# A two-layer hybrid transformer step: the output projection in two 512-column halves, and the residual adds of the expert mix on GpSimd

## Chip, cores and metric

One NeuronCore of a Trainium2 chip runs the whole program in one launch. The metric is the device time of one execution in microseconds (us), as the median of several; lower is better. The engines are TensorE (PE, with its weight loads PEld), VectorE (DVE), ScalarE (ACT), GpSimd (POOL) and SyncE (SP), which here only issues DMAs.

## The reference, cut to what matters

640 tokens (128 context, 512 latent) of width 1024 in float32 go through two layers. Each layer has a mixing half (three mixers, merged by gates, then one output projection) and a mixture of experts.

```
y  = sum_n(gates_n * proj_n) @ w_out            # merged (640 x 1024) @ w_out (1024 x 1024)
x  = x + gt1 * rmsnorm(y, g_post_mix)
h  = rmsnorm(x, g_pre_ffn) * (1 + sc2) + sh2
y  = hier_moe(h, ...)                           # top-2 of 4 experts inside the top-1 of 4 groups
x  = x + gt2 * rmsnorm(y, g_post_ffn)           # the next layer's input
```

## The kernel before

The activations stay in SBUF, 128 tokens to a tile, TT = 5 tiles. Each engine runs its own program, and semaphores join them. TensorE works through a fixed list of jobs (`plan_jobs`), each of which takes one of three PSUM pairs in turn.

Weights come through a ring of six units of SBUF, each 2048 float32 per partition (1 MB). `plan_chunks` lists every load: its key, its first unit, how many units it takes, and the job after which the units are free again. SP walks this list in order. Ahead of each load it waits (L610) until TensorE has finished the jobs that used these units, and then issues one DMA (L615). A load that takes two units waits for whatever held either of them.

Around the change the ring looks like this. The last of the six merge groups (g = 5) has its two gate chunks in units 0 and 1, its branch chunk in 2 (with a split copy in 3). Group 4's branch chunk and its copy were in 4 and 5. `w_out` is loaded into units 4, 5, 0, 1: in the kernel before as four chunks ("out", 0..3) of 256 columns, one unit each. Each is released by the job ("y", 4). Chunk 2 can be loaded when the gate jobs that read unit 0 are done, chunk 3 when the very last gate job, ("gate", *LAST), is done. After that job TensorE still does the last branch job, and ScalarE issues a load of the residual (`x2`, 2.5 MB, L899, also behind ("gate", *LAST)) and then six broadcasts of modulation rows (512 KB each, L903 to L908, behind `merged`) on its own DMA queue. The next load on SP's queue is ("mod", 6), 2 MB.

TensorE waits for `merged` (all eight merged channel tiles written by VectorE), then computes the five output tiles ("y", t): `out_tile` goes over four column quarters with eight products (128x128 by 128x256) each. For t = 0 it waits for each quarter's load just ahead of that quarter. Each float32 product shows as two MATMUL instructions in the profile. y 0 and y 1 follow each other; from there on y tiles alternate with transposes and router products in the order of `TAIL`.

The experts' results lie in DRAM (`expert_out`). At the end of a layer GpSimd issues ten gathers (two for each tile, L1561), and then only waits for them, resets its DMA state (L1566) and reports. For each tile t ScalarE scales the first pick (`first_gated`, L968), VectorE adds the second times its gate (`mix`, L1455), ScalarE squares and sums (L975), VectorE and ScalarE take the inverse root (`inverse_root`, L1294 and L1296; `root`, L919), VectorE multiplies by it and by the gain row (L1464, signals `normed`), and VectorE adds that to `x2` (L1467, signals `added`, for the last tile `x2_new`). `mix(t + 1)` stands ahead of tile t's inverse root. ScalarE has squares of the new `x2` to take as well (`token_squares`, L678), each after `added` of its tile. SP stores the tiles (L662). When all four compute engines have reported (`layer_done`), SP clears the semaphores and the next layer starts.

Of the kernel before, what the change touches and what calls it, by code (L numbers as in the profile page):

```python
# [7 lines left out]
ALU = mybir.AluOpType  # L8
# [5 lines left out]
P = 128  # L14
D = 1024
KD = D // P
N_CTX, N_LAT = 128, 512
T = N_CTX + N_LAT
TT = T // P
# [41 lines left out]
NUNIT = 6  # L61
# [93 lines left out]
def plan_chunks():  # L155

    win = {kind: HALF_OF[((kind,), 1)] for kind in ("nk", "nv", "nq", "u")}
    chunks = [((kind,), 2 * i % NUNIT, 2, ("parts", win[kind])) for i, kind in enumerate(("nk", "nv", "nq", "u"))]
    chunks += [(("low", 0), 2, 2, ("low", TT - 1)), (("low", 1), 4, 2, ("low", TT - 1))]
    chunks += [(("mod", 0), 0, 2, ("mod", 0)), (("mod", 1), 2, 2, ("mod", 1))]  # L160
    chunks += [(("ukv",), 4, 2, ("kn", NM - 1)), (("uq",), 0, 2, ("qm", NH - 1))]
    chunks += [(("mod", n), at, 2, ("mod", n)) for n, at in ((2, 2), (3, 4), (4, 0), (5, 2))]
    for g, (c, n) in enumerate(GROUPS):
        u = group_unit(g)
        chunks += [(("gate", c, n, a), u + a, 1, ("gate", 4 * c + 2 * a + 1, n)) for a in range(2)]
        chunks.append((("branch", c, n), (u + 2) % NUNIT, 1, ("branch", 4 * c + 3, n)))
    u = group_unit(len(GROUPS))
    chunks += [(("out", i), (u + i) % NUNIT, 1, ("y", TT - 1)) for i in range(4)]
    chunks += [(("mod", n), (u + 2 * (n - N_IN) + 4) % NUNIT, 2, ("mod", n)) for n in range(N_IN, NMOD)]
    return chunks  # L170

# [15 lines left out]
def bass_hybrid_step(nc, x0, k_cache_t, v_cache, ckv_cache_t, kpe_cache_t, c_t, mod_aux, w_mod, w_in, w_pool,  # L187
# [3 lines left out]
    jobs, chunks = plan_jobs(), plan_chunks()  # L191
    PAIR_OF = {key: i % NPAIR for i, key in enumerate(jobs)}
# [3 lines left out]
    with ExitStack() as ctx:  # L196
# [17 lines left out]
        ring, ring_r = twins("ring", NUNIT * UNIT)  # L214
# [76 lines left out]
        mergedT = view(r1, 0, KD * T, k=KD)  # L291
# [5 lines left out]
        x2 = view(r1, KD * T, TT * D, t=TT)  # L297
# [28 lines left out]
        picks = [view(ysT, 2 * t * D, 2 * D, a=2) if t < 2 else view(r1, (0, 2, 10)[t - 2] * D, 2 * D, a=2) for t in range(TT)]  # L326
# [88 lines left out]
        filled = [sem(f"filled{i}") for i in range(NPAIR)]  # L415
# [20 lines left out]
        x2_new, h2_ready, h2_stored = sem("x2_new"), sem("h2_ready"), sem("h2_stored")  # L436
# [4 lines left out]
        picked = [sem(f"picked{i}") for i in range(TT)]  # L441
# [6 lines left out]
        gated, normed, added = sem("gated"), sem("normed"), sem("added")  # L448
# [4 lines left out]
        def pair_for(eng, key):  # L453

            if USE_OF[key] > 1:
                eng.wait_ge(freed[PAIR_OF[key]], USE_OF[key] - 1)
            return pair[PAIR_OF[key]]
# [23 lines left out]
        def ring_view(buf, key, k, n):  # L481

            return view(buf, UNIT_OF[key] * UNIT, k * n, k=k)
# [45 lines left out]
        def _(sp):  # L529
# [24 lines left out]
            with sp.Fori(0, DEPTH) as L:  # L554
                def src(key):

                    kind = key[0]
                    wl = w_in[ds(L, 1)].rearrange("a (k p) n -> p (a k) n", p=P)
                    if kind == "mod":
                        j, ahead = MODS[key[1]]  # L560
                        w = w_mod[ds((L + ahead) % DEPTH, 1)].rearrange("a (k p) n -> p (a k) n", p=P)
                        return w[:, :, j * 512:(j + 1) * 512]
                    if kind in ("u", "nq", "nk", "nv"):
                        c0 = {"u": U_AT, "nq": NQ_AT, "nk": NK_AT, "nv": NV_AT}[kind]
                        return wl[:, :, c0:c0 + 512]
                    if kind == "low":
                        c0 = LOW_AT + key[1] * (LOW // 2)
                        return wl[:, :, c0:c0 + LOW // 2]
                    if kind == "ukv":
                        return w_ukv[ds(L, 1)].rearrange("a (k p) n -> p (a k) n", p=P)  # L570
                    if kind == "uq":
                        return w_uq[ds(L, 1)].rearrange("a (k p) n -> p (a k) n", p=P)
                    if kind == "gate":
                        c0 = G_AT + key[2] * D + key[1] * 512 + key[3] * 256
                        return wl[:, :, c0:c0 + 256]
                    if kind == "branch":
                        w = w_branch[ds(L, 1)].rearrange("a n (k p) d -> p (a n k) d", p=P)
                        return w[:, 4 * key[2]:4 * key[2] + 4, key[1] * 512:(key[1] + 1) * 512]
                    w = w_out[ds(L, 1)].rearrange("a (k p) n -> p (a k) n", p=P)
                    return w[:, :, key[1] * 256:(key[1] + 1) * 256]  # L580

                def zero_spare_blocks():

# [21 lines left out]
                for key, _, _, _ in chunks:  # L605
# [8 lines left out]
                    k, n = s.shape[1], s.shape[2]  # L614
# [379 lines left out]
        def _(dve):  # L994
            V = nc.vector
# [16 lines left out]
            with dve.Fori(0, DEPTH) as L:  # L1012
# [71 lines left out]
                for a in range(2):  # L1084
                    for t in range(TT):
                        ps = await_job(dve, ("nv", a, t))
# [6 lines left out]
                for m in range(NM):  # L1093
                    ps = await_job(dve, ("u", m))
# [17 lines left out]
                for t in range(TT):  # L1112
# [9 lines left out]
                    last = V.tensor_scalar(tm[:, QL:QL + KVL], tm[:, QL:QL + KVL], rstd2[:, 2 * t + 1:2 * t + 2],  # L1122
                                           None, ALU.mult)
                    if t:
# [8 lines left out]
                        last = V.tensor_tensor(kp, kp, rot, ALU.add)  # L1133
# [118 lines left out]
                for h in range(NH):  # L1252
                    ps = await_job(dve, ("qm", h))
# [18 lines left out]
                for i, (m, n) in enumerate(MERGE):  # L1272
                    ps = await_job(dve, ("branch", m, n))
# [94 lines left out]
                ps = await_job(dve, ("cnt", 0))  # L1368
# [14 lines left out]
                for t in range(TT):  # L1383
                    last = V.scalar_tensor_tensor(out=slots[:, t, :], in0=blk_start, scalar=float(BLOCK),
                                                  in1=slots[:, t, :], op0=ALU.mult, op1=ALU.add)
# [31 lines left out]
                ps = await_job(dve, ("list", 0))  # L1417
# [41 lines left out]
                for t in range(TT):  # L1459
                    a = picks[t][:, 0, :]  # L1460
                    if t + 1 < TT:
                        mix(t + 1)
                    inverse_root(t, 2 * TT + t + 1)
                    V.scalar_tensor_tensor(out=a, in0=a, scalar=rstd[:, t:t + 1], in1=gb2[:, min(t, 1), :],  # L1464
                                           op0=ALU.mult, op1=ALU.mult).then_inc(normed, 1)
                    dve.wait_ge(normed, t + 1)
                    V.tensor_tensor(x2[:, t, :], x2[:, t, :], a, ALU.add).then_inc(added if t < TT - 1 else x2_new, 1)  # L1467

                dve.wait_ge(x2_new, TT + 1)
                dve.sem_inc(layer_done, 1)  # L1470
                dve.wait_ge(go["dve"], 1)
# [4 lines left out]
        def _(pool):  # L1476
            G = nc.gpsimd
            pool.wait_ge(consts_in, 16)
            pool.wait_ge(tables_in, 16 * ROWS)
            with pool.Fori(0, DEPTH) as L:  # L1480
# [35 lines left out]
                for g, w in enumerate(POOL_W):  # L1516
                    u = u_pad[:, g, :]
# [40 lines left out]
                for t in range(TT):  # L1558
                    for k in range(2):
                        i = k * TT + t  # L1560
                        pool.indirect_dma_start(picks[t][:, k, :], None, expert_out,  # L1561
                                                bass.IndirectOffsetOnAxis(ap=slot_ids[:, i:i + 1], axis=0))\
                            .then_inc(picked[t], 16)
                for t in range(TT):
                    pool.wait_ge(picked[t], 32)
                pool.dma_reset()  # L1566
                pool.sem_inc(layer_done, 1)
                pool.wait_ge(go["pool"], 1)
# [4 lines left out]
        def _(pe):  # L1573
            pe.wait_ge(cv_ready, 1)
            pe.wait_ge(consts_in, 16)
            for i in range(4):
                pe.wait_ge(pro_in[i], 16)
                for k in range(KD):
                    for j in range(MT):
                        last = nc.tensor.matmul(pair[i // 2][32 * j:32 * j + 2, (i % 2) * 512:(i % 2) * 512 + MW], cvec[:, k, :],  # L1580
                                                pro_w[i][:, k, j * MW:(j + 1) * MW], start=k == 0, stop=k == KD - 1,
                                                skip_group_check=True)
                last.then_inc(pro_filled, 1)
            pe.wait_ge(pro_rows, 4 * MT)
            with pe.Fori(0, DEPTH) as L:
                def chunk(key, k, n):

                    await_landed(pe, key)
                    return ring_view(ring, key, k, n)

                def mm(out, lhsT, rhs, first, last):
                    return nc.tensor.matmul(out, lhsT, rhs, start=first, stop=last, skip_group_check=True)  # L1592
# [33 lines left out]
                def tokens(key, parts, kt, lhs, t):  # L1626

                    ps = pair_for(pe, key)
                    for w, a, n in parts:
                        for k in range(kt):  # L1630
                            last = mm(ps[:, a:a + n], lhs[:, k, t * P:(t + 1) * P], w[:, k, :], k == 0, k == kt - 1)
                    last.then_inc(filled[PAIR_OF[key]], 1)
# [23 lines left out]
                for a in range(2):  # L1656
                    pe.wait_ge(parts_ready, 3 + a)
                    for t in range(TT):
                        ps = pair_for(pe, ("nv", a, t))
# [198 lines left out]
                for i, (m, n) in enumerate(MERGE):  # L1858
# [6 lines left out]
                    if i == POOL_AT:  # L1865
                        pool_products()
                pe.wait_ge(merged, KD)
                def out_tile(t):
                    ps = pair_for(pe, ("y", t))
                    for i in range(4):  # L1870
                        w = chunk(("out", i), KD, 256) if t == 0 else ring_view(ring, ("out", i), KD, 256)
                        for k in range(KD):
                            last = mm(ps[:, i * 256:(i + 1) * 256], mergedT[:, k, t * P:(t + 1) * P], w[:, k, :], k == 0, k == KD - 1)
                    last.then_inc(filled[PAIR_OF[("y", t)]], 1)

                def tail_turn(t):
                    pe.wait_ge(h2_ready, t + 1)
# [177 lines left out]
```

## Time and profile before

| | us |
|---|---|
| median of 3 runs | 2141.65 (2141.54, 2141.65, 2149.69) |
| the profiled execution | 2149.69, span 2147.9 |
| PE busy | 1905.1 (89% of the span) |
| PEld busy | 1590.1 (74%) |
| DVE busy | 775.7 (36%) |
| ACT busy | 564.6 (26%) |
| POOL busy | 168.0 (8%) |
| mean granted TensorE clock | 0.949 of full speed |

The span runs from the first to the last instruction of the profiled execution. The layer loop runs twice, so each stage is there twice, some 1062 us apart. The output projection starts at 720.7 us and at 1783.1 us; the mix of the experts' results is at 1073 to 1106 us and at 2112 to 2147 us.

### The profile page before, as it was taken

To read this page: it belongs to the slowest core of one execution; us is meant where nothing else is said; L and a number is where in the kernel's file an instruction comes from. 1 tells how busy PE (TensorE), PEld (TensorE's weight loads), DVE (VectorE), ACT (ScalarE), POOL (GpSimd) and SP (SyncE) were. 2 spreads that over 40 slices of the span, in tenths; PEclk is the share of its full clock that TensorE was granted. 3 is DMA by queue.
4 is the path that set the end of the run, shared out by engine and by line. 5 is a ranking of instruction groups with operands and counts; after the bars stand their busy time and mean duration, and the time that the engine had idled before them with its cause. 6 is when DMAs were issued, how large, how long until landed. Compare 5 with 4: busy or idle time off the path is not lost.

```text
span 2147.9 us, 30625 instructions
## 1 busy us (share of the span) xinstructions
PE 1905.1 (89%) x12556; PEld 1590.1 (74%) x12556; DVE 775.7 (36%) x1426; ACT 564.6 (26%) x909; POOL 168.0 (8%) x192
## 2 busy tenths in 40 slices
PE   3799898999999996999818998989999999979992
PEld 1698555779999884888708975556899998748881
DVE  1421556753222235111062226477423222341113
ACT  1311251652121120111152103526422111201113
POOL 0201510000000000011020033100000000000101
PEclk8799999999999997999958999999999999989996
DMA  9413352211132418999692123121113214389995
GB/s 338 149 62 82 121 168 79 99 59 60 60 99 74 171 70 309 347 351 361 236 312 84 50 63 140 40 79 60 60 60 99 74 64 177 132 299 359 355 342 206
DMA packets 197424, 340.94 MB, mean 159 GB/s; under 512 B 9948, under 2 KB 121964, under 8 KB 196972
## 3 DMA queue, kind: packets, MB, share of 16 engines
q1 hardware_dynamic: 167804, 266.16, 36.0%
q10 hardware_dynamic: 21728, 44.83, 5.9%
q0 software_dynamic: 7776, 28.32, 3.7%
q8 instruction: 85, 1.39, 0.3%
q14 instruction: 31, 0.25, 0.0%
HBM read 309.50 MB, written 41.30 MB: 163 GB/s over the span
## 4 chain that ended last, share of the span: by engine, by line
PE 79%; DVE 8%; DMA 5%; ACT 3%; issue 3%; SPq 1%; ACTq 1%; POOL 1%; POOLq 0%; DVEq 0%
PE pair L1592 70%; PE opair L1592 5%; PE pair L1638 3%; DVE mid L1178 1%; DMA ring<-in_w_mod 1%; DMA r<-mod_rows 1%; DMA r<-h_rows,ids 1%; DVE r L1434 1%; ACT r L959 1%; DVE mid L1190 1%; SPq L533 1%; ACT ysT_r L742 1%; ACTq L735 0%; DMA ysT<-in_mod_aux 0%; DVE mid L1307 0%
## 5 line engine op out<-in xcount | busy, mean ns | idle before, releaser
L1592 PEld LDWEIGHTS pair<-r,ring 128*128 128x128 f32 x2176 | 252.7, 195 | 18.7 <-issue 15.3
L1592 PE MATMUL pair<-r,ring 128*128 128x128 f32 x2176 | 253.2, 278 | 2.6 <-DVE r L1430 2.6
L1592 PE MATMUL pair<-hT_r,mid_r 128*128 128x320 f32 x768 | 237.3, 309 | 0.0
L1592 PE MATMUL pair<-r_r,ring_r 128*128 128x320 f32 x832 | 211.8, 309 | 2.2 <-DVE ring_r L1051 2.2
L1592 PE MATMUL pair<-ring,r 128*128 128x256 f32 (+1 forms) x776 | 204.7, 422 | 6.7 <-DVE r L1280 3.6
L1638 PE MATMUL pair<-cst,mid 128*128 128x128 f32 (+1 forms) x668 | 107.4, 300 | 113.6 <-DVE mid L1070 80.9
L1638 PEld LDWEIGHTS pair<-cst,mid 128*128 128x128 f32 (+1 forms) x668 | 82.0, 152 | 158.4 <-DVE mid L1070 85.0
L1592 PEld LDWEIGHTS pair<-ring,r 128*128 128x128 f32 x776 | 146.6, 191 | 53.2 <-issue 24.4
L1592 PE MATMUL pair<-ysT_r,mid_r 128*128 128x256 f32 (+1 forms) x768 | 170.5, 313 | 17.2 <-issue 17.2
L1592 PE MATMUL pair<-mid_r 128*128 128x320 f32 x576 | 178.9, 311 | 1.6 <-issue 1.6
L1592 PE MATMUL pair<-r_r,mid_r 128*128 128x256 f32 (+2 forms) x576 | 179.3, 311 | 0.0
L1592 PE MATMUL pair<-mid_r,ring_r 128*128 128x320 f32 x576 | 178.0, 309 | 0.0
L1592 PEld LDWEIGHTS pair<-r_r,ring_r 128*128 128x128 f32 x832 | 145.7, 188 | 2.8 <-DVE ring_r L1051 2.8
L1592 PEld LDWEIGHTS pair<-ysT_r,mid_r 128*128 128x128 f32 x768 | 131.9, 194 | 18.0 <-issue 18.0
L1592 PEld LDWEIGHTS pair<-hT_r,mid_r 128*128 128x128 f32 x768 | 144.2, 188 | 0.5 <-issue 0.5
L1276 DVE TENSOR_TENSOR r<-pair,r 128x640 f32<-128x640 f32 x48 | 39.5, 823 | 274.8 <-PE pair L1592 274.8
L1434 DVE TENSOR_TENSOR r<-r,pair 128x256 f32<-128x256 f32 x34 | 14.3, 421 | 343.4 <-ACT r L959 343.4
L1592 PE MATMUL pair<-r 96*128 96x320 f32 (+4 forms) x512 | 122.3, 431 | 6.4 <-issue 6.4
L881 ACT ACTIVATE r<-pair 128x640 f32<-128x640 f32 x48 | 33.8, 703 | 297.5 <-PE pair L1592 297.5
L1550 POOL COPY ids<-src_ids 128x1 uint32 x34 | 6.2, 184 | 1348.3 <-DVE src_ids L1418 529.2
L1592 PEld LDWEIGHTS pair<-r_r,mid_r 128*128 128x128 f32 x576 | 110.5, 192 | 0.0
L1592 PEld LDWEIGHTS pair<-mid_r 128*128 128x128 f32 x576 | 108.1, 188 | 3.0 <-issue 2.6
(247 smaller groups left out, 2919.1 us busy)
## 6 DMA issues: line engine op xcount, KB each, us to landing
ring<-in_w_mod SPq DMA_DIRECT2D x27, 2048.0 KB, 9.5
ring<-in_w_gate SPq DMA_DIRECT2D x34, 1024.0 KB, 7.0
ring<-in_w_up SPq DMA_DIRECT2D x34, 1024.0 KB, 12.2
ring<-in_w_down SPq DMA_DIRECT2D x34, 1024.0 KB, 10.9
ring<-in_w_in SPq DMA_DIRECT2D x24, 1024.0 KB, 7.3
expert_out<-r ACTq DMA_DIRECT2D x34, 512.0 KB, 7.4
ring<-in_w_in SPq DMA_DIRECT2D x8, 2048.0 KB, 13.6
ring<-in_w_branch SPq DMA_DIRECT2D x12, 1024.0 KB, 5.1
```

Source lines behind the costliest of these rows:

```text
L533: sp.dma_start(pro_w[i], w_mod[0, :, i * 512:(i + 1) * 512].rearrange("(k p) n -> p k n", p=P)).then_inc(pro_in[i], 16)
L742: ins = nc.scalar.copy(out, rows)
L881: nc.scalar.activation(sig[:, i % 2, :], ps[:, MID:MID + T], ACT.Sigmoid)\
L959: nc.scalar.activation(sil[:, s, :], pair[1][:, s * 512:s * 512 + FF], ACT.Silu).then_inc(sil_ready, 1)
L1178: V.tensor_tensor_reduce(by_columns(na_probs[i % 3][:, a * w:(a + 1) * w]), by_columns(ps[:, a * 512:a * 512 + w]), bias, -1.0, MOST, ALU. ...
L1190: ins = V.tensor_scalar(own, own, na_inv[i % 2][:, a:a + 1], None, ALU.mult)
L1276: ins = V.tensor_tensor(mergedT[:, m, :] if first else sig[:, i % 2, :], ps[:, MID:MID + T], sig[:, i % 2, :], ALU.mult)
L1434: V.tensor_tensor(hid[:, s, :], sil[:, s, :], pair[1][:, s * 512 + FF:s * 512 + 2 * FF], ALU.mult)\
L1550: G.tensor_copy(src_id[s], src_ids[:, ds(it * 2 + s, 1)]).then_inc(id_ready, 1)
L1592: return nc.tensor.matmul(out, lhsT, rhs, start=first, stop=last, skip_group_check=True)
L1638: last = nc.tensor.transpose(ps[0:s.shape[1], a:a + P], s, ident)
```

## The change

`w_out` is loaded in two chunks of 512 columns and two units each instead of four of 256 columns and one unit. `out_tile` uses the general helper `tokens`, with two halves of eight products (128x128 by 128x512). The two loads are waited for where `wa` and `wb` are defined, ahead of the first output tile. The adds to `x2` of tiles 0 to 3 at the end of a layer move from VectorE to GpSimd, behind its gathers; VectorE keeps that of tile 4.

```diff
     u = group_unit(len(GROUPS))
-    chunks += [(("out", i), (u + i) % NUNIT, 1, ("y", TT - 1)) for i in range(4)]
+    chunks += [(("out", i), (u + 2 * i) % NUNIT, 2, ("y", TT - 1)) for i in range(2)]
...
                     w = w_out[ds(L, 1)].rearrange("a (k p) n -> p (a k) n", p=P)
-                    return w[:, :, key[1] * 256:(key[1] + 1) * 256]
+                    return w[:, :, key[1] * 512:(key[1] + 1) * 512]
...
                                            op0=ALU.mult, op1=ALU.mult).then_inc(normed, 1)
-                    dve.wait_ge(normed, t + 1)
-                    V.tensor_tensor(x2[:, t, :], x2[:, t, :], a, ALU.add).then_inc(added if t < TT - 1 else x2_new, 1)
-
+
+                dve.wait_ge(normed, TT)
+                V.tensor_tensor(x2[:, TT - 1, :], x2[:, TT - 1, :], a, ALU.add).then_inc(x2_new, 1)
...
-                for t in range(TT):
+                for t in range(TT - 1):
                     pool.wait_ge(picked[t], 32)
+                    pool.wait_ge(normed, t + 1)
+                    G.tensor_tensor(x2[:, t, :], x2[:, t, :], picks[t][:, 0, :], ALU.add).then_inc(added, 1)
+                pool.wait_ge(added, TT - 1)
+                pool.wait_ge(picked[TT - 1], 32)
                 pool.dma_reset()
...
                 pe.wait_ge(merged, KD)
+                wa, wb = chunk(("out", 0), KD, 512), chunk(("out", 1), KD, 512)
                 def out_tile(t):
-                    ps = pair_for(pe, ("y", t))
-                    for i in range(4):
-                        w = chunk(("out", i), KD, 256) if t == 0 else ring_view(ring, ("out", i), KD, 256)
-                        for k in range(KD):
-                            last = mm(ps[:, i * 256:(i + 1) * 256], mergedT[:, k, t * P:(t + 1) * P], w[:, k, :], k == 0, k == KD - 1)
-                    last.then_inc(filled[PAIR_OF[("y", t)]], 1)
+                    tokens(("y", t), [(wa, 0, 512), (wb, 512, 512)], KD, mergedT, t)
```

## Rows read from the trace of the kernel before

**Rows 1.** The chain that ended last, in order of time: start, us, what.

```profile
467.94 250.99 PE pair L1592 x1696
720.70 27.89 PE pair L1592 x128
749.46 13.83 PE pair L1592 x64
```

**Rows 2.** Timeline of PE around the first y tiles: start, us, instruction, count.

```profile
718.61 0.31 PE L1592 MATMUL pair<-u_sb_r,ring_r 128*128 128x320 f32 x1
720.70 27.89 PE L1592 MATMUL pair<-ring,r 128*128 128x256 f32 x128 [1.77 <-DVE r L1280]
749.30 13.98 PE L1592 MATMUL pair<-ring,r 128*128 128x256 f32 x64
763.12 1.86 PE L1592 MATMUL pair<-router_sb,mid 128*128 128x20 f32 x16
...
1783.09 27.89 PE L1592 MATMUL pair<-ring,r 128*128 128x256 f32 x128 [1.78 <-DVE r L1280]
```

**Rows 3.** Timelines of SP's and ACT's queues: the issues around the last gate.

```profile
676.85 1.00 SPq L615 DMA_DIRECT2D ring<-in_w_out  x2
...
694.45 0.37 SPq L615 DMA_DIRECT2D ring<-in_w_out  x1
...
715.57 0.37 SPq L615 DMA_DIRECT2D ring<-in_w_out  x1
...
715.50 0.48 ACTq L899 DMA_DIRECT2D r<-out_x_res  x1
...
1777.96 0.37 SPq L615 DMA_DIRECT2D ring<-in_w_out  x1
```

**Rows 4.** DMA issues from 715.5 to 716 us, then two of the whole span.

```profile
r<-out_x_res ACTq DMA_DIRECT2D x1, 2560.0 KB, 11.7
ring<-in_w_out SPq DMA_DIRECT2D x1, 1024.0 KB, 12.1
...
ring<-in_w_mod SPq DMA_DIRECT2D x27, 2048.0 KB, 9.5
...
ring<-in_w_branch SPq DMA_DIRECT2D x12, 1024.0 KB, 5.1
```

**Rows 5.** DMA queues from 717 to 719, 719 to 727, 729 to 737 us: packets, MB.

```profile
q1 hardware_dynamic: 375, 0.38, 55.0%
q10 hardware_dynamic: 66, 0.27, 39.5%
...
q10 hardware_dynamic: 639, 2.55, 79.4%
q1 hardware_dynamic: 638, 0.65, 23.3%
...
q10 hardware_dynamic: 540, 1.97, 63.6%
q1 hardware_dynamic: 540, 1.11, 38.2%
```

**Rows 6.** Windows, PE only: window, length, PE busy (count), granted clock, DMA share, GB/s.

```profile
1068.00:1071.00 3.00, 0.46 (x2) 1.00 0.16 66
1071.00:1073.00 2.00, 0.00 (x0) 0.53 0.41 164
1138.00:1142.00 4.00, 3.66 (x17) 0.50 0.11 16
1142.00:1143.00 1.00, 1.00 (x7) 0.61 0.89 219
1143.00:1145.00 2.00, 2.00 (x15) 1.00 1.03 394
```

**Rows 7.** Weight loads of 512-column products (the experts' down product), and the MATMULs.

```profile
1064.76 3.70 PE L1592 MATMUL opair<-ring,r 128*128 128x512 f32 x8 [0.93 <-DVE r L1434]
1065.30 0.19 PEld L1592 LDWEIGHTS opair<-ring,r 128*128 128x128 f32 x1 [0.24 <-issue]
...
1067.44 0.19 PEld L1592 LDWEIGHTS opair<-ring,r 128*128 128x128 f32 x1 [0.24 <-issue]
```

**Rows 8.** Timeline of the mix of the second layer, tiles 0, 1 and 4.

```profile
2123.76 1.98 POOL L1561 DMA_INDIRECT r<-expert_out,ids  x1 [0.30 <-issue]
...
2126.39 1.28 DVE L1464 SCALAR_TENSOR_TENSOR ysT<-ysT,small,hT 128x1024 f32<-128x1024 f32 x1
2127.11 1.04 ACT L975 ACTIVATE ysT<-ysT 128x1024 f32<-128x1024 f32 x1
2127.71 1.22 DVE L1467 TENSOR_TENSOR r<-r,ysT 128x1024 f32<-128x1024 f32 x1
2128.86 1.28 DVE L1455 SCALAR_TENSOR_TENSOR r<-r,small 128x1024 f32<-128x1024 f32 x1
2130.66 1.28 DVE L1464 SCALAR_TENSOR_TENSOR ysT<-ysT,small,hT 128x1024 f32<-128x1024 f32 x1
...
2143.60 1.22 DVE L1467 TENSOR_TENSOR r<-r 128x1024 f32<-128x1024 f32 x1
...
2144.86 1.06 ACT L678 ACTIVATE mid<-r 128x1024 f32<-128x1024 f32 x1 [0.73 <-DVE r L1467]
```

**Rows 9.** Timelines of DVE and POOL where both work, start of layer 1.

```profile
1120.72 1.23 DVE L1070 TENSOR_TENSOR mid<-mid,r 128x1024 f32<-128x1024 f32 x1
1121.87 3.39 DVE L1068 SCALAR_TENSOR_TENSOR mid<-r,small 128x1024 f32<-128x1024 f32 x1
1125.29 2.43 DVE L1070 TENSOR_TENSOR mid<-mid,r 128x1024 f32<-128x1024 f32 x1
...
1121.11 3.07 POOL L1497 TENSOR_TENSOR r_r<-hT,ysT_r 128x1024 fp32r<-128x1024 f32 x1 [35.04 <-ACT hT L744]
1124.13 7.96 POOL L1501 TENSOR_TENSOR r_r<-hT,ysT_r 128x512 fp32r<-128x512 f32 x4
```

**Rows 10.** Two lines of POOL over the span: count, duration ns min/median/max.

```profile
L1509 POOL TENSOR_TENSOR r<-r,cst x2: 4502/4511/4520, 209.1 to 1269.9; 128x2048 f32<-128x2048 f32 x2
...
L1566 POOLq DRAIN  x2: 285/290/296, 1091.4 to 2130.2; - x2
```

## Prediction, made before the changed kernel ran

> **What bounds the kernel now.** I read the chain of waits first. Between 468 and 763 us it is TensorE alone: the merge, then the y tiles, 128 instructions for y 0 and y 1, 64 for each later tile [rows 1]. So the y tiles lie on the path that sets the end, and a wait of TensorE ahead of y 0 is paid in full, in each layer. The timeline of PE around it gives the present gap: the last branch product starts at 718.61 and takes 0.31, y 0 starts at 720.70, held by VectorE's last merge add (1.77 us) and by no load [rows 2].
>
> Next I asked what the queues do in that gap. SP issues two quarters of `w_out` at 676.85, the third at 694.45, the fourth at 715.57, just after the last gate job; ScalarE issues the 2.5 MB of `x2` at 715.50. In layer 1 the fourth goes out at 1777.96 and y 0 starts at 1783.09: the same 5.13 us as in layer 0 (720.70 - 715.57) [rows 2, 3]. The fourth quarter, 1 MB, lands 12.1 us after its issue, at 727.7, and `x2` after 11.7 [rows 4]. That is 7.0 us after y 0 has begun. It costs nothing today only because the fourth quarter is needed after three quarters of a tile: 48 of 64 instructions of 13.82 us (749.30 to 763.12 for one tile), so at 731.1 [rows 2]. The slack is 3.4 us.
>
> Why 12.1 us for 1 MB? The queue view shows it: from 719 to 727 us queue 1 (SP's) and queue 10 (ScalarE's) moved 638 and 639 packets, 0.65 and 2.55 MB. From 729 to 737, when SP's next load with 2 KB rows is at work, it is 540 and 540, 1.11 and 1.97 MB [rows 5]. The two queues take turns packet by packet, so a load is priced by its packets, not its bytes, as long as ScalarE's queue is full. That queue holds 2.5 MB of `x2` and 3 MB of rows in packets of about 4 KB (2.55 MB / 639), some 1,400 of them.
>
> **The change part by part.**
>
> *Two loads instead of four.* The first half goes out at 676.85 as before and is long there. The second takes units 0 and 1, so it waits for the last gate and goes out at 715.57, now with all its 2 MB: 8 x 128 rows of 2 KB, again 1,024 packets. Up to 719 us queue 1 moved 0.38 MB within the last 2 us [rows 5]; that and the little before it are about 0.43 MB, or 215 of the new packets. The other 809 go at the pace of the 2 KB stretch, 540 in 8 us = 67.5 per us: 12.0 us, the last at 731.0. The old load checks the method: about 400 packets by 719, 624 more at 638 / 8 = 79.8 per us, the last at 726.8, landed at 727.7, so 0.9 for the landing. The new half lands near 731.9.
>
> *The wait moves ahead of tile 0.* `wa` and `wb` are both awaited before any product of y 0. Start of y 0: 731.9 instead of 720.7, 11.2 us later. I take 11.1, as the 540 hold a short dip. Nothing else on TensorE can run meanwhile, for all later jobs stand behind the wait in its program. Behind y 0 wait ScalarE's squares, then VectorE, and through them all of the tail; nothing there has room of its own. Bounds: with the queue to itself a 2 MB load lands after 9.5 us (median of 27) [rows 4], which gives 725.1 and 4.4 us; at twice the fourth quarter's 12.1 us it would be 739.8 and 19.1 us.
>
> *The clock.* TensorE would be idle from 718.9 to 731.8. At the layer's end it stops at 1068.5 (1064.76 + 3.70) [rows 7]; the granted clock is 1.00 until 1071 and 0.50 right after. When it resumes at 1138.3, the clock is 0.50 to 1142 and 0.61 on average in the next us, then 1.00 [rows 6]. So the idle time costs the clock, and some 4.5 us of work run at 1.2 instead of 2.4 GHz: 2.2 us more. Bounds: 0, if it holds, and 2.5.
>
> *Wider products.* One tile of 64 instructions of 256 columns takes 13.82 us [rows 2]. The expert product with 512 columns has its weight loads from 1065.30 to 1067.44, five steps of 0.428 us; 32 of these are 13.70 [rows 7]. It gains 0.12 a tile, 0.6 a layer. Columns set the time either way, and the weight load (0.19) fits behind either. Bounds: no gain, and 0.6.
>
> *Four adds on GpSimd.* In the mix VectorE has three wide operations a tile: 1.28, 1.28 and 1.22 us, from one L1464 at 2126.39 to the next at 2130.66 is 4.27 [rows 8]. Without the add, and with nothing in the way, I replayed the remaining steps with their own durations and waits: the second L1464 1.15 us earlier, then ScalarE with its four operations a tile is as full as VectorE, and the last add would start 3.3 us earlier. That is the most it can give.
>
> But the rows where GpSimd and VectorE both read two SBUF tiles show a price. A VectorE operation of this kind, 1.28 us in [rows 8], takes 3.39, and one of 1.23 takes 2.43, just while GpSimd works [rows 9]. Read as turns, the times fit: GpSimd starts at 1121.11 and is held by L1070 until 1121.95; L1068, issued at 1121.87, ends at 1125.26, so it began near 1123.98 if it took its 1.28. GpSimd then held the operands for 2.03 us for 1024 columns [rows 9]; the product L1509 of 2048 columns gives 2.26 for each 1024 [rows 10]. I take 2.04, the case with the same two wide inputs; bounds 2.0 and 2.3.
>
> Now each tile needs in turn: `mix` 1.28 (it follows L1464 at once, ahead of GpSimd's wake-up), the GpSimd add 2.04, and L1464 1.28, which is ready in the middle of that add and waits. From the end of the first L1464 at 2127.67: 4 adds of 2.04, 4 L1464 and 3 mixes of 1.28, the last add of 1.22, and some 0.3 of gaps: 18.6 us, so 2146.3 against 2144.8 now (2143.60 + 1.22) [rows 8]. The cost is 1.5 us a layer instead of a gain of 3.3. ScalarE's last squares follow `x2_new` as before (2144.86), and fourth `added` comes at about 2143.6, in time for the square ahead. Ahead of GpSimd's `layer_done` the drain of 0.29 us [rows 10] now stands behind its fourth add and still ends before ScalarE's last square. The gathers are untouched: the last is issued by 2125.74 [rows 8], before the first add.
>
> The Trainium skill says the same thing more sharply (SBUF — State Buffer, "Who interferes with whom"): a VectorE instruction with two SBUF inputs and a GpSimd instruction that reads SBUF take an exclusive lock, and the loser waits for the whole of the other. The trace agrees (3.39 instead of 1.28). Were the port shared by halves instead, each add of 2.04 us would slow VectorE by about 1.0: 4.1 in all against the 3.3 that they free, so this part would cost 0.8 instead of 1.5 and the sum below would be 27.0.
>
> **Sum.** Per layer 11.1 + 2.2 - 0.6 + 1.5 = 14.2, twice 28.4 us. Against the profiled execution that is 2149.7 + 28.4 = 2178.1. That execution is 8.0 us above the median of the three, and every term is a difference within a stage, so I carry them over: 2141.65 + 28.4 = 2170.0.
>
> **Rivals.**
> 1. *GpSimd's adds are free*: the lock doesn't hold VectorE up, and the full 3.3 is gained. For it: GpSimd has nothing else to do after its gathers (2125.74), and each add has a tile's time. Against it: [rows 9]. 2 x (11.1 + 2.2 - 0.6 - 3.3) = +18.8: 2160.5.
> 2. *The second half moves as if alone* (4.4 us of stall instead of 11.1), say because 2 KB packets get a larger share. Against it: the even turns of [rows 5]. 2 x (4.4 + 2.2 - 0.6 + 1.5) = +15.0: 2156.7.
> 3. *No slower*: the second half is hidden, as its quarters were. It would have to be there 5.1 us after its issue, what a 1 MB load from `w_branch` takes [rows 4]. Then 2 x (-0.6 + 1.5) = +1.8: 2143.5. A loss below 0.5% (10.7 us) needs stall and clock together under 4.5 a layer, so a landing by about 723.0, 7.4 us after issue.
> 4. *Longer stall*: the load takes twice the old 12.1 us: 2 x (19.1 + 2.2 - 0.6 + 1.5) = +44.4: 2186.
> 5. *Faster*: hidden load and free adds, 2 x (-0.6 - 3.3) = -7.8: 2133.9, still within 0.5%.
>
> **Chances.** Half a per cent is about what a measurement of this kernel can tell from no change. Forecast 0.64, rival 1 0.14, rival 2 0.10, rival 3 0.06, rival 4 0.05, rival 5 0.01. Slower by over 0.5% are the forecast and rivals 1, 2 and 4: 0.93. Rivals 3 and 5 make 0.06 for no difference, and I leave 0.01 for faster. The range for 8 in 10 takes in the forecast and rivals 1 and 2, with the bounds of the landing (1 us either way), the clock and GpSimd's hold above it: 2156 to 2179.
>
> **What would show it.** Right: y 0 starts 16 us after the last `w_out` issue instead of 5.1, released by that DMA, with a landing of 16 us; PE's clock is 0.5 for about 4 us behind it; y tiles of 13.7 us; GpSimd adds of 2 to 3.5 us by the records, and L1464 lengthened to 2 us or more; last add 1.5 us later after the last gather. Wrong: a landing below 10 us, packets of the two queues not in equal numbers, a clock of 1.00 at y 0, or L1464 still at 1.28 us beside GpSimd's adds.

## The result and the profile after

The changed kernel takes 2178.25 us (median of four runs, 2177.26 to 2179.66); the kernel before, with one more run beside these, 2144.06. The ratio is 1.0156, interval 1.0138 to 1.0175: slower, by 34.2 us between the medians. Against the 13 executions of the kernel before that ran beside the first experiments (median 2146.17) it is 32.1 us. The chain that ended last now has a piece ahead of the y tiles that was not there [rows 1]. Chain of the kernel after (start, us, what):

```profile
716.41 18.61 DMA ring<-in_w_out
735.02 0.25 issue
735.26 30.50 PE pair L1596 x64
```

The timeline of PE after, to be laid beside [rows 2]:

```profile
735.26 30.50 PE L1596 MATMUL pair<-ring,r 128*128 128x512 f32 x64 [15.55 <-DMA ring<-in_w_out]
765.60 1.04 PE L1642 MATMUL pair<-cst,ysT 128*128 128x128 f32 x8
766.48 13.90 PE L1596 MATMUL pair<-ring,r 128*128 128x512 f32 x32
...
1813.73 21.56 PE L1596 MATMUL pair<-ring,r 128*128 128x512 f32 x43 [15.52 <-DMA ring<-in_w_out]
```

The last row is the second layer's and is cut off by its window; the whole pair of tiles there takes 30.57 us. TensorE idles 15.55 us in one layer and 15.52 in the other, where it idled 1.77. y 0 starts 18.85 us after the last `w_out` issue (735.26 - 716.41) instead of 5.13. y 0 and y 1 together take 30.50 us instead of 27.89; a later tile takes 13.90 instead of 13.98. The windows after (columns as in [rows 6]: after the count in brackets the granted clock, the DMA share and GB/s) show why the pair is longer, in the same way as at the start of a layer:

```profile
735.00:739.00 4.00, 3.74 (x5) 0.50 1.02 400
739.00:740.00 1.00, 1.00 (x3) 0.50 1.03 397
740.00:742.00 2.00, 2.00 (x5) 0.77 1.05 387
742.00:746.00 4.00, 4.00 (x11) 1.00 0.31 113
```

Now the transfer. DMA issues of the kernel after from 716 us on, against [rows 4]:

```profile
r<-out_x_res ACTq DMA_DIRECT2D x1, 2560.0 KB, 12.3
ring<-in_w_out SPq DMA_DIRECT2D x1, 2048.0 KB, 18.6
```

And the queues of the kernel after, 716 to 719 and 719 to 727 us (against [rows 5]); behind them those of the kernel before from 715.2 to 718.2, which is the same stretch after the issue:

```profile
q10 hardware_dynamic: 73, 0.30, 50.3%
q1 hardware_dynamic: 2, 0.00, 0.3%
...
q10 hardware_dynamic: 528, 2.16, 67.1%
q1 hardware_dynamic: 523, 1.07, 35.3%
```

```profile
q1 hardware_dynamic: 349, 0.36, 44.4%
q10 hardware_dynamic: 14, 0.06, 5.7%
```

From 719 to 727 us the two queues take even turns, at 65.4 packets per us each. All queues together move 404 GB/s in these 8 us, and 400 GB/s in the same stretch of the kernel before, where the turns came at 79.8 per us: with the total about the same, a turn takes longer when SP's packet holds 2 KB instead of 1 KB. But before 719 queue 1 has moved 2 packets, where the old kernel had moved 349. That is the surprise of the result, and the experiments return to it.

The mix of the second layer after, against [rows 8] (timeline, all engines):

```profile
2157.01 1.29 DVE L1464 SCALAR_TENSOR_TENSOR ysT<-ysT,small,hT 128x1024 f32<-128x1024 f32 x1
...
2158.21 1.28 DVE L1455 SCALAR_TENSOR_TENSOR r<-r,small 128x1024 f32<-128x1024 f32 x1
2158.44 3.25 POOL L1567 TENSOR_TENSOR r<-r,ysT 128x1024 f32<-128x1024 f32 x1 [2.10 <-DVE ysT L1464]
...
2160.02 2.76 DVE L1464 SCALAR_TENSOR_TENSOR ysT<-ysT,small,hT 128x1024 f32<-128x1024 f32 x1
...
2171.91 2.34 POOL L1567 TENSOR_TENSOR r<-r 128x1024 f32<-128x1024 f32 x1 [1.23 <-DVE r L1464]
...
2172.29 3.04 DVE L1464 SCALAR_TENSOR_TENSOR r<-r,small,hT 128x1024 f32<-128x1024 f32 x1
2175.36 1.22 DVE L1468 TENSOR_TENSOR r<-r 128x1024 f32<-128x1024 f32 x1
```

GpSimd's add is issued while `mix` (L1455) runs and its record lasts 3.25 us; when nothing is ahead of it (tile 3) it is 2.34. L1464 starts while the add runs and takes 2.76, or 3.04, instead of 1.28. The last add starts 18.35 us after the first L1464 (2175.36 - 2157.01), where it was 17.21 (2143.60 - 2126.39).

A layer's balance: 13.72 (start of y 0) + 2.77 (the pair at the low clock: 30.50 against 27.73 for two tiles of wide products at full clock, measured below) - 0.4 (five tiles of wide products at 0.08) + 1.14 (mix) = 17.2; twice that is 34.5 us, and 34.2 were measured. The agreement is closer than it should be. The median of the kernel before moves by 2 us with the executions that it is taken from (so 32.1 above), and the traces show that part of the loss is given back: from the start of y 0 to the experts' steady stretch (the first 10.86 us piece of the chain) it is 144.7 and 144.8 us in the two layers, where it was 143.9 and 144.4, although the y tiles alone should add 2.4. TensorE's later wait for `in_w_mod` is 3.65 and 4.27 us instead of 4.82 and 4.85; with the old loads of `w_out` it lies anywhere from 3.6 to 5.6 in the runs below, so this may be chance.

### The profile page after: what moved, and what is told of

Same layout as the page of the kernel before. It is cut to its first block, busy times and chain, and to the rows that moved or that the text cites. A ratio compares the mean times of both kernels' runs of the same rounds, so it can differ in the third digit from the quotient of the medians.

```text
span 2179.6 us, 29979 instructions
## 1 busy us (share of the span) xinstructions
PE 1911.7 (88%) x12236; PEld 1532.5 (70%) x12236; DVE 780.6 (36%) x1418; ACT 564.7 (26%) x909; POOL 191.4 (9%) x200
## 4 chain that ended last, share of the span: by engine, by line
PE 77%; DVE 10%; DMA 5%; issue 3%; ACT 3%; SPq 1%; POOL 1%; ACTq 0%; DVEq 0%; POOLq 0%
PE pair L1596 68%; PE opair L1596 5%; PE pair L1642 3%; DMA ring<-in_w_out 2%; DVE mid L1178 1%; DMA r<-mod_rows 1%; DMA ring<-in_w_up 1%; DVE r L1434 1%; ACT r L959 1%; SPq L533 1%; DVE mid L1190 1%; DMA ysT<-in_mod_aux 0%; DVE mid L1070 0%; DVE mid L1219 0%; DVE mid L1307 0%
## 5 line engine op out<-in xcount | busy, mean ns | idle before, releaser
L1596 PE MATMUL pair<-ring,r 128*128 128x512 f32 x456 | 207.8, 611 | 34.1 <-DMA ring<-in_w_out 31.1
L1596 PE MATMUL pair<-ysT_r,mid_r 128*128 128x256 f32 (+1 forms) x768 | 172.0, 315 | 16.3 <-issue 16.3
L1596 PEld LDWEIGHTS pair<-ring,r 128*128 128x128 f32 x456 | 86.7, 195 | 140.2 <-issue 132.2
## 6 DMA issues: line engine op xcount, KB each, us to landing
ring<-in_w_down SPq DMA_DIRECT2D x34, 1024.0 KB, 11.1
```

## Experiments

The theory: the second half of `w_out` can only be asked for at the last gate, its 1,024 packets take turns with ScalarE's, and TensorE now needs the whole of it at y 0; beside this GpSimd's adds and VectorE's two-operand operations shut each other out. The rivals are in each expectation.

**One part at a time.** The projection alone is the change without its lines of the mix, the adds alone is the change without its lines of `w_out`.

> Only the projection part of the change; the four adds stay on VectorE. Theory (the stall ahead of y 0 makes nearly all of the loss, GpSimd's adds cost 1.1 us a layer): 2178.25 - 2 x 1.1 = 2176, y 0 starts 18.9 us after the issue of the second half. Rival (the adds on GpSimd save time and hide some of the stall): slower than the whole change, by up to 6.6 us.

Measured: 2174.68 us against 2146.17, ratio 1.014 (1.0122 to 1.0158). y 0 starts 18.91 and 18.73 us after the issue.

> Only the adds on GpSimd; the projection as before. Lock theory: L1464 takes 2.8 us beside an add, the last add ends 1.1 us later after the first L1464, time before + 2.3 us. Rival (adds are free, the 2.3 us come from the shifted projection): before - 6.6 us.

Measured: 2149.02 against 2146.17, ratio 1.0013 (1.0003 to 1.0023). L1464 takes 1.28, 2.77, 2.76, 2.77 and 3.04 us, the last add starts 18.37 us after the first. Both parts lose, the projection about ten times as much, and both rivals fall: taking the adds back to VectorE makes the change faster, not slower, and the adds alone save nothing. The two losses, 28.5 and 2.9 us, make 31.4 of the change's 32.1.

**The wait ahead of y 0, or the transfer?** First the change with the second half awaited where it is used:

```diff
-                wa, wb = chunk(("out", 0), KD, 512), chunk(("out", 1), KD, 512)
+                wa = chunk(("out", 0), KD, 512)
+                wb = ring_view(ring, ("out", 1), KD, 512)
...
+                        if t == 0 and i == 1:
+                            await_landed(pe, ("out", 1))
```

> The change with the second half awaited only ahead of its own products in tile 0. Theory (the transfer's end is the cause, and the early wait only adds to it): y 0 starts at the merge's end, runs 6.9 us, then waits some 7 us for the same landing at 18.6 us after issue. The clock falls all the same. Gain against the change 6.8 us a layer, so 2164.6. Rival (the place of the wait is the whole loss): about the time of before + 3.

Measured: 2163.48, ratio 1.0085 (1.0067 to 1.0103). PE of this kernel:

```profile
719.36 7.13 PE L1596 MATMUL pair<-ring,r 128*128 128x512 f32 x16 [1.78 <-DVE r L1280]
732.88 22.38 PE L1596 MATMUL pair<-ring,r 128*128 128x512 f32 x48 [6.39 <-DMA ring<-in_w_out]
```

Half of y 0 is now done under the transfer, and 6.39 us of waiting are left. Then the mirror of it: the kernel before with its four 1 MB loads, but all four awaited ahead of y 0.

```diff
+                for i in range(4):
+                    await_landed(pe, ("out", i))
```

> The kernel before with nothing changed but the place of the waits: all four quarters of w_out are awaited ahead of y 0. Theory: y 0 starts when the last quarter lands, 12.1 us after its issue instead of 5.13, so 7.0 us later; TensorE idles 8.8 us, the clock falls, 2.5 us more: 2 x 9.5 us, before + 19. Rival (the two large loads, not the early wait, make the stall): before.

Measured: 2162.89 against 2145.97, ratio 1.0083 (1.0063 to 1.0102). y 0 starts 12.53 us after the last issue:

```profile
729.40 30.03 PE L1592 MATMUL pair<-ring,r 128*128 128x256 f32 x128 [9.17 <-DMA ring<-in_w_out]
```

So the early wait alone loses 17 us on the old loads, and the doubled last load loses some 14 with the late wait (17.3 less the 2.9 that the adds alone lost). That is 31 in sum, and the projection, which has both, loses 28.5. The loss has two parts of about the same size, and neither rival is the whole.

**Is it the turns with ScalarE's queue?** The change, with `x2` asked for only when the second half is there:

```diff
                 await_job(act, ("gate", *LAST))
+                await_landed(act, ("out", 1))
                 act.wait_ge(x_stored, L * (16 * TT) + 16)
```

> The change, with ScalarE's 2.5 MB load of x2 issued only when the second half has landed. Theory (two queues take turns packet by packet): alone, the half moves its 1,024 packets at near 200 per us and lands 7.5 to 8.5 us after issue instead of 18.6; TensorE idles 4 to 5 us instead of 15.6. 10 to 11 us less a layer, less what the later x2 and rows cost (0 to 3 us a layer): 2155 to 2161. Rival (2 MB in 2 KB rows take about 16 us whatever else runs): 2178, or later by the x2.

Measured: 2156.84 against 2146.17, ratio 1.0052 (1.0035 to 1.0069). The second half lands after 7.8 us, y 0 starts 8.01 us after the issue, and queue 1 moves 713 packets from 716 to 720 us, alone:

```profile
ring<-in_w_out SPq DMA_DIRECT2D x1, 2048.0 KB, 7.8
...
q1 hardware_dynamic: 713, 1.46, 98.5%
```

The same 2 MB in the same rows take 7.8 us instead of 18.6 when nothing shares the engines. y 0 starts 10.84 us earlier after the issue, 21.7 for both layers, and the median is 21.4 below the change: the later `x2` cost nothing that can be seen.

**Packets or bytes?** The kernel before with its four loads of 1 MB, cut into two column halves times two halves of the rows. Each has 512 rows of 2 KB instead of 1,024 of 1 KB, and the products are 512 columns wide, with the four waits where they were.

```diff
-                    return w[:, :, key[1] * 256:(key[1] + 1) * 256]
+                    return w[:, key[1] % 2 * 4:key[1] % 2 * 4 + 4, key[1] // 2 * 512:(key[1] // 2 + 1) * 512]
...
+                        w = chunk(("out", i), 4, 512) if t == 0 else ring_view(ring, ("out", i), 4, 512)
+                        for j in range(4):
+                            k = i % 2 * 4 + j
...
```

> The kernel before with four loads of w_out, each with its own unit and wait as before, but cut as two column halves times two halves of the rows: each load is 1 MB in 512 rows of 2 KB, and the products are 512 columns wide. Adds on VectorE as before. Theory (a load is priced by its packets; its slack decides): the last load has 512 packets instead of 1,024, lands 9 to 11 us after issue, before it is needed 15 us after issue, and no wait of y 0 comes up. Only the gain of the wide products is left: 0.12 us a tile, 1.2 us in all, before - 1. Rival (512-column products or 2 KB rows have a cost of their own at y 0): slower than before.

Measured: 2142.23 against 2145.72, ratio 0.9986 (0.9975 to 0.9997). The last load and the y tiles of this kernel:

```profile
ring<-in_w_out SPq DMA_DIRECT2D x1, 1024.0 KB, 9.1
```

```profile
719.77 27.73 PE L1592 MATMUL pair<-ring,r 128*128 128x512 f32 x64 [1.78 <-DVE r L1280]
747.35 1.04 PE L1638 MATMUL pair<-cst,ysT 128*128 128x128 f32 x8
748.22 13.90 PE L1592 MATMUL pair<-ring,r 128*128 128x512 f32 x32
```

The same megabyte at the same moment lands after 9.1 us in 512 packets and after 12.1 in 1,024 [rows 4]. Packets are not the whole price, though: the change's second half also has 1,024 packets and landed after 18.6, as its packets are of 2 KB and began behind ScalarE's. Wide products are worth what this shows: 27.73 for 27.89, 13.90 for 13.98. That is 0.8 us over ten tiles; the 3.5 between the medians is more than that, and the interval reaches down to 0.6. TensorE's later wait for `in_w_mod` is 3.68 and 3.70 us here against 4.82 and 4.85, but a run with the old loads (the adds alone) has 3.60 in one of its layers, so this is not shown to come from the change.

**Where the head start went.** In the change SP's issue is at 716.41 and ScalarE's at 716.29, in the kernel before 715.57 and 715.50 [rows 3]. Yet before, queue 1 moved first, and after, queue 10. Three small copies on ScalarE ahead of its `x2` issue push it 1.12 us behind SP's:

```diff
+                for _ in range(3):
+                    chain(nc.scalar.copy(idle_out, idle_in))
                 act.wait_ge(x_stored, L * (16 * TT) + 16)
```

> The change with three small copies on ScalarE (some 0.6 us) ahead of its load of x2, so that SP's second half is issued first by more. In the kernel before, SP's queue moved 349 packets before ScalarE's began; in the change it began 1.2 us behind it. Theory (the two issues are served one after the other, and whichever comes first has the path to itself for a while): the first packet comes 1.2 us after issue instead of 2.4, some 150 to 250 packets go ahead of x2, and the half lands 16 us after issue instead of 18.6: 2 x 2.5 us less, 2173. Rival (2 KB loads simply start later): 2178.

Measured: 2167.84 against 2145.72, ratio 1.0104 (1.0087 to 1.0121): 10.4 us less than the change, twice what I expected. The load lands after 11.6 us instead of 18.6. That would be 14 us for both layers; why the medians show 10.4 is open. Queues of this kernel from 717 to 721 us (the issues are at 716.70 and 717.82):

```profile
q1 hardware_dynamic: 483, 0.99, 75.4%
```

Queue 10 moves nothing up to 721 us, 3.2 us after its issue. So of two loads asked for at nearly the same time, one begins 1.0 to 1.2 us after its issue in every kept trace, and the other 2.3 to 2.5 us after it (3.8 and 3.9 here); up to then the first has the engines to itself. Wherever ScalarE issued 0.07 us ahead of SP, SP's load went first, and wherever it issued 0.11 or 0.12 us ahead, ScalarE's did. But all cases of the wider gap are kernels with the 2 MB load, so that the gap decides the order is not shown. Here the 2 MB load went first, so its size alone does not hold it back. Why the later one starts so late is open.

**The clock.** The change with 28 products on data that is there already (written over by y 0) ahead of the wait:

```diff
+                ps = pair_for(pe, ("y", 0))
+                for k in range(28):
+                    mm(ps[:, 0:256], mergedT[:, 0, 0:P], mergedT[:, 1, 0:256], True, True)
                 wa, wb = chunk(("out", 0), KD, 512), chunk(("out", 1), KD, 512)
```

> The change with 28 products of 128x256 on data that is already there put between the merge's end and the wait for the two halves (56 instructions, some 12.1 us; their sums are written over by y 0 and used nowhere). Theory: TensorE idles 2 to 3 us instead of 15.6, the clock stays at 1.00 and y 0 with y 1 takes 27.5 us instead of 30.5; y 0 starts at the same time. 2 x 2.6 to 3.0 us less than the change: 2172.5 to 2173. Rival (the low clock behind a wait is not caused by the idle time, or costs nothing there): 2178.

Measured: 2177.53 against 2145.72, ratio 1.0153 (1.0135 to 1.0171): no saving that can be told from none. PE of this kernel, layer 0:

```profile
719.30 12.35 PE L1596 MATMUL pair<-r 128*128 128x256 f32 x56 [1.77 <-DVE r L1280]
734.05 27.70 PE L1596 MATMUL pair<-ring,r 128*128 128x512 f32 x64 [2.39 <-issue]
```

The clock part is as expected in layer 0: 27.70 us instead of 30.50, at a granted clock of 1.00. But the half now lands after 19.7 us instead of 18.6 (y 0 at 19.83), which takes back 1.0, and in layer 1 the pair still takes 29.40. There the granted clock stays at 1.00 through the added products and the 2.48 us of waiting, and is 0.50 from 1808 to 1811 us, just after y 0 has started at 1807.34. In layer 0 a wait of 2.39 us was not followed by such a fall; the cause of the difference is open. Keeping TensorE busy is no cure for a late transfer. Why the landing moved by 1.1 us is open.

**The lock.** The lock is the reading that a VectorE operation with two SBUF inputs and a GpSimd add exclude each other for their whole length. TensorE is idle in the mix, so its PSUM tiles are free. The kernel before with the adds on GpSimd, and `mix` written to PSUM, from where ScalarE's squares read it too:

```diff
-                    V.scalar_tensor_tensor(out=a, in0=b, ...)
+                    V.scalar_tensor_tensor(out=mixes[t % 4][:, :], in0=b, ...)   # mixes = pair + [opair]
...
-                    V.scalar_tensor_tensor(out=a, in0=a, scalar=rstd[:, t:t + 1], ...)
+                    V.scalar_tensor_tensor(out=a, in0=mixes[t % 4][:, :], scalar=rstd[:, t:t + 1], ...)
```

> The kernel before with the adds on GpSimd and VectorE's mix written to the idle PSUM tiles, so that L1464 reads one operand from PSUM and one from SBUF. Lock theory: L1464 is back at 1.28 us beside GpSimd's add; only the mix can still meet an add. A tile takes some 3.4 us, the last add starts 13 to 14 us after the first L1464 (17.2 before, 18.4 in the change): before - 6 to - 8 us. Rival (VectorE is slowed by any GpSimd work beside it): as with the adds alone, before + 2 us.

Measured: 2145.26 against 2145.72, ratio 1.0001 (0.999 to 1.0012). L1464 (here L1465) is at 1.28 or 1.29 in all five cases, with GpSimd's add beside it, and the last add starts 15.68 us after the first, not 13 to 14. The `mix` of tile 4, which still reads two SBUF tiles, meets GpSimd's third add:

```profile
2124.18 1.56 DVE L1456 SCALAR_TENSOR_TENSOR opair<-r,small 128x1024 f32<-128x1024 f32 x1
2126.27 1.28 DVE L1465 SCALAR_TENSOR_TENSOR r<-pair,small,hT 128x1024 f32<-128x1024 f32 x1
2128.15 3.19 DVE L1456 SCALAR_TENSOR_TENSOR pair<-r,small 128x1024 f32<-128x1024 f32 x1 [0.60 <-ACT r L969]
...
2127.91 2.34 POOL L1568 TENSOR_TENSOR r<-r 128x1024 f32<-128x1024 f32 x1
```

The last add comes 1.5 us a layer earlier than before (17.21), which the medians do not show; that is open. So ScalarE's scaled pick goes to PSUM too (that of tile 4 waits for the first L1464, whose PSUM tile it takes):

```diff
-                    nc.scalar.mul(picks[t][:, 0, :], picks[t][:, 0, :], gate1[:, t, :])
+                    nc.scalar.mul(mixes[t % 4][:, :], picks[t][:, 0, :], gate1[:, t, :])
...
-                    V.scalar_tensor_tensor(out=a, in0=b, ..., in1=a, ...)
+                    V.scalar_tensor_tensor(out=m, in0=b, ..., in1=m, ...)        # m = mixes[t % 4][:, :]
```

> The kernel before with the adds on GpSimd, and both ScalarE's scaled pick and VectorE's mix in the idle PSUM tiles: no VectorE operation of the mix but the last add reads two SBUF tiles. Lock theory: no VectorE operation is lengthened, GpSimd's adds take 2.3 us each, and ScalarE's four operations a tile (3.3 us) set the pace; the last add starts 13.9 us after the first L1464 instead of 17.2: 2 x 3.3, before - 6.6. Rival: the mix with PSUM alone had its last add at 15.7, and the rest is not the lock: before - 3.

Measured: 2142.39 against 2145.97, ratio 0.999 (0.9978 to 1.0003). In the mix all is as the lock theory says: VectorE's operations are at 1.28 and 1.29 throughout, GpSimd's four adds at 2.35 each, and the last add starts 13.47 us after the first L1464 (17.21 before). That is 3.7 us a layer, but the median gives 3.6 for both layers. Most of the rest goes with the stores. From 2128 to 2140 us the DMA engines are at 94 to 104%, with 2 MB of rows for the next layer and the five stores of `x2`; the last stores wait there. In the kernel before, the last one lands 2.6 us after its issue; here the last two take 5.6 (last add, then the DMA issues from 2135 to 2137 us):

```profile
2135.16 1.24 DVE r L1472
```

```profile
out_x_res<-r SPq DMA_DIRECT2D x2, 512.0 KB, 5.6
```

The span ends 7.24 us after the last add (2142.4 - 2135.16), against 4.30 (2147.9 - 2143.60). In the first layer TensorE starts again 12.38 us after the last add, against 10.71, and the stores issued from 1094 us on land after 5.8 us, against 2.9 for the last two before. In the two layers together 4.6 of the 7.4 us are lost in this way. That the crowded engines are the cause is read from the traces and was not tested. The control has the PSUM operands and keeps all adds on VectorE:

> As e10, but all five adds stay on VectorE: PSUM operands alone. Theory (PSUM only keeps VectorE out of GpSimd's way): same operations, same lengths, last add 17.2 us after the first L1464, the time of before. Rival (the PSUM operands themselves save time): before - 3 or less.

Measured: 2145.75 against 2145.97, ratio 1.0 (0.9987 to 1.0013). Its last add starts 17.21 us after the first L1464 (here L1468), as in the kernel before. PSUM by itself gives nothing; it only keeps VectorE out of GpSimd's way.

**The two mended parts together.**

> e10 and the loads cut by columns and rows of e7 together: before - 6.6 - 1.2 = before - 7.8. Rival: no gain beyond e7 (before - 3.5 as measured, of which the traces explain 1.2).

Measured: 2139.68 against 2145.97, ratio 0.9974 (0.9962 to 0.9985). It beats both kernels, the one before by 6.3 us and the change by 38.6. I had expected 7.8 from the traces; the two parts measured alone, 3.5 and 3.6, make 7.1.

## Why the prediction was right, and where it missed

The forecast was 2170.0 and the measured time is 2178.25, just inside the upper end of the range (2156 to 2179). The loss was to be 28.4 and is 34.2. The other 2.4 us are the kernel before itself, 2144.06 now against the 2141.65 that the forecast was built on. That the time fell inside the range is in part luck: it is 0.75 us below the upper end, and the stall of y 0 missed by 2.6 us a layer, where the range had allowed the landing 1 us either way.

- *The wait of y 0.* The mechanism held: the last load waits for the last gate, takes turns packet by packet, and all of it is awaited before y 0 (shown by the runs with the late wait, with the four early waits and with `x2` behind). The step that failed is "that and the little before it are about 0.43 MB, or 215 of the new packets": 2 packets had gone by 719 us. The pace behind it was right (65.4 per us against my 67.5). With 1,022 packets at 65.4 per us to 727 us and 71.1 from there on (569 in 8 us), and 0.9 for the landing it comes to 735, as measured. The term was 11.1 and is 13.7, or 5.2 of the 5.8 us missing (34.2 - 28.4). I had taken the head start of the old queue for a property of the load; the late copies show that it belongs to whoever goes first. "Priced by its packets, not its bytes" is also too short: the pace of the turns depends on the size of both queues' packets, 79.8 per us with 1 KB beside 4 KB and 65.4 with 2 KB. The sum had used the pace of a 2 KB stretch, so this did no harm.
- *The clock.* 2.2 was 2.8 in layer 0: the low level lasted from 735.3 to about 741, some 5.6 us, not 4.5.
- *Wide products.* 0.6 a layer was 0.4: the gain is 0.08 a tile, not 0.12. The step of 0.428 us from the experts' products gave 13.70 for a tile, and the y tile was a little above it.
- *Adds on GpSimd.* 1.5 was 1.14. Order and blocking were as written: `mix` first, then the add, then L1464. The turn of a tile was 4.49 us (from one L1464 to the next, 2160.02 to 2164.51 and on to 2169.00) instead of 4.60, because the records follow each other more closely than end to end; three such turns are the 0.3. The size alone does not decide between the lock and the port shared by halves, which was to cost 0.8: 1.14 lies in the middle. What decides is that `mix` at 2158.21 keeps its 1.28 us although the add is issued at 2158.44, in its midst: the operation that came first is not slowed, and the add has all of the wait. With the last two-operand reads gone, VectorE's operations take 1.28 us beside GpSimd's 2.35, and the PSUM control shows that nothing else was gained. The Trainium skill (SBUF — State Buffer, "Who interferes with whom") calls the pair of SBUF ports that VectorE and GpSimd share an exclusive lock. This trace agrees. The free gain of 3.3 that I gave as a bound is there when the lock is avoided (3.7), but part of it is lost at the DMA engines, which I had not looked at.
- *Rivals.* 1 (free adds) fell with the adds alone, 2 (second half as if alone) with the turns seen from 719 us on; the run with `x2` behind shows what it would have been. 3 and 5 needed the load hidden and fell with the 15.5 us of idle time. 4 (24 us of transfer) did not come either, but the 18.6 measured lie some way from my 16.3 towards it.

## What to carry to other kernels

A load that can only be issued late should be small, in packets and in bytes, and awaited at its first use: with the wide layout cut into four by rows as well as columns, the last load had half the packets, and TensorE did not wait for it. Before an operation is moved to an idle engine, look for a place in the same trace where the two engines work side by side, and see whether the records lengthen. And a chain that gets shorter may find the next limit at once, here, by the traces, the stores' DMA.

## What the runs showed of the hardware that was not expected

- Two loads issued within 0.12 us on two queues: the first moves packets 1.0 to 1.2 us after its issue, the second 2.3 to 2.5 (3.8 and 3.9 where it was issued 1.1 us behind). A gap of 0.07 or 0.12 us went with opposite orders.
- With both queues full, 528 and 523 packets of 4 and 2 KB in 8 us: even turns by packet, so the queue with the smaller rows gets less of the bandwidth. The total stays at 400 to 404 GB/s, so the pace of the turns falls from 79.8 to 65.4 per us when the 1 KB packets become 2 KB.
- A GpSimd add of 128x1024 float32 is 2.35 us alone and 3.25 when a VectorE operation with two SBUF inputs is at work at its start; VectorE's 1.28 becomes 2.76 to 3.19 behind it. The record of either engine takes in the time that it is held up. With one of VectorE's two inputs in PSUM it stays 1.28.
- 15.5 us of idle time put TensorE at the lower of its two clock levels for 5.6 us after it resumed, which cost 2.8 us.
